# Compression in two column halves, a 128-row gate-bias product, and one score product for both groups

### What is the reference?

```python
def compress_blocks(x, pos_emb, w1, w2):       # sparse attention, once for keys, once for values
    ...                                        # 15 blocks of 32 tokens, stride 16, for each of 2 groups
    return jax.nn.silu(flat @ w1) @ w2         # w1: 2048 x 256, w2: 256 x 64

k_cmp = rmsnorm(compress_blocks(k_cmp_in, cmp_pos[0], cmp_w1[0], cmp_w2[0]), k_norms[0])
v_cmp = compress_blocks(v_cmp_in, cmp_pos[1], cmp_w1[1], cmp_w2[1])
...
s_c = jnp.einsum('bqgrd,bngd->bgrqn', qb, k_cmp) * scale + bias_c    # 8 heads in 2 groups, 15 blocks
...
g = jax.nn.sigmoid(gate_logits + b_gate[layer])                      # 3 x 1024 columns
merged = g[:, :, 0] * y_sb + g[:, :, 1] * y_nsa + g[:, :, 2] * y_mla
```

### What does the change do?

The keys' compression products go to columns 0 to 46 of the array and rows 0 to 46 of the bank, the values' to columns 64 to 110 and rows 64 to 110, both over columns 0 to 255 of the bank and in turns. They are read out as 111 rows of 256 and turned by two transposes of 111 rows in place of four of 47. The bias operands have 128 rows, those past the 44 in use zero, in place of 44. The compressed scores take one product per pair of heads, whose moving operand holds both groups' 16 columns, so four per token tile in place of eight.

```diff
@@ -235,8 +235,8 @@
         posT = sb("posT", [P, 4, 16])
         mla_gain = sb("mla_gain", [P, DEPTH, 2, MQ])
         trig = sb("trig", [P, 2, NT, 16])
-        bgate = sb("bgate", [BGATE_LO + 12, 512], F32R)
-        gate_row = sb("gate_row", [BGATE_LO + 12, 12], F32R)
+        bgate = sb("bgate", [P, 512], F32R)
+        gate_row = sb("gate_row", [P, 12], F32R)
         bgate_in = proj[0:12, 1, IN_COLS - 512:IN_COLS]
         router = sb("router", [P, KD, N_EXPERTS])
         table = sb("table", [64, 8])
@@ -257,7 +257,7 @@
         early = yT[:, :, :].rearrange("p a b -> p (a b)")
         ch_raw, ch, ce = (early[:, o:o + 4 * n].rearrange("p (f n) -> p f n", f=4) for o, n in ((0, 48), (192, 30), (312, 30)))
         ckv_c = cmp_x[0:16, 1, 0:2, :].rearrange("p g (f d) -> p (g f) d", f=2)
-        c1_rows = early[0:CMP_ROWS, 1024:1536]
+        c1_rows = early[0:64 + CMP_ROWS, 1024:1280]
         csq = early[0:16, 512:640].rearrange("p (g d) -> p g d", g=2)
         kcT = sb("kcT", [P, 2, 16])
 
@@ -708,9 +708,10 @@
                     act_e.wait_ge(*((head_sums, NT * L + NT) if t == 0 else (mla_sums, NT * L + 1)))
                     act(tmp[:, 0:768], mqk[:, t, :, :].rearrange("p h d -> p (h d)"), ACT.Square).then_inc(mla_sq, 1)
                 key = (L, "c1")
-                read_out(key, c1_rows, ps[0:CMP_ROWS, bank(key), :])
+                read_out(key, c1_rows, ps[0:64 + CMP_ROWS, bank(key), 0:256])
                 key = (L, "c1t")
-                read_out(key, ch_raw[:, :, 0:CMP_ROWS], ps[:, bank(key), 0:192].rearrange("p (f n) -> p f n", f=4)[:, :, 0:CMP_ROWS])
+                read_out(key, ch_raw.rearrange("p (k h) n -> p k h n", k=2)[:, :, :, 0:CMP_ROWS],
+                         ps[:, bank(key), 0:256].rearrange("p (h k n) -> p k h n", h=2, k=2)[:, :, :, 0:CMP_ROWS])
                 act_e.wait_ge(ch_ready, L + 1)
                 act(ce[:, :, :], ch[:, :, :], ACT.Exp, scale=-1.0).then_inc(ch_exp, 1)
                 projection_out(L, 7, 0)
@@ -978,11 +979,10 @@
                 V.tensor_copy(posT[:, :, :].rearrange("p a b -> p (a b)"), ps[:, 6, P:P + 64])
                 dve.wait_ge(setup_pe, 3)
                 V.tensor_copy(rvec, ps[0:8, 7, :]).then_inc(setup_dve, 1)
-                link(V.tensor_scalar(bgate[:, :], ones[0:BGATE_LO + 12, 0:1].to_broadcast([BGATE_LO + 12, 512]), 0.0, None, ALU.mult))
+                link(V.tensor_scalar(bgate[:, :], ones[:, 0:1].to_broadcast([P, 512]), 0.0, None, ALU.mult))
                 link(V.tensor_copy(bgate[0:12, :], bgate_in))
                 V.tensor_tensor(bgate[BGATE_LO:BGATE_LO + 12, :], bgate_in, bgate[0:12, :].bitcast(F32), ALU.subtract)
-                V.tensor_tensor(gate_row[:, :], ident[0:BGATE_LO + 12, 0:12], ident[0:BGATE_LO + 12, BGATE_LO:BGATE_LO + 12],
-                                ALU.add).then_inc(bgate_ready, 1)
+                V.tensor_tensor(gate_row[:, :], ident[:, 0:12], ident[:, BGATE_LO:BGATE_LO + 12], ALU.add).then_inc(bgate_ready, 1)
 
             def head_sums_of(L, t):
                 dve.wait_ge(head_sq, 2 * (NT * L + t) + 2)
@@ -1523,7 +1523,7 @@
             def add_gate_bias(L, c, b):
 
                 row = 6 * L + c - N_MIX_CHUNKS
-                return mm(b, gate_row[:, row:row + 1].to_broadcast([BGATE_LO + 12, P]), bgate[:, :], start=False, stop=True)
+                return mm(b, gate_row[:, row:row + 1].to_broadcast([P, P]), bgate[:, :], start=False, stop=True)
 
             def project_split(L, c):
 
@@ -1592,10 +1592,11 @@
                     bank_read(pe, (L, "xt", t, 2))
                 for kv in range(2):
                     weights_landed(pe, (L, "w1", kv))
-                    w1 = slot_view(slot_of((L, "w1", kv)), 16, 256)
-                    for c in range(16):
-                        ins = mm(ps[0:CMP_ROWS, bank(key), 256 * kv:256 * kv + 256], cmp_tokens[:, kv, c:c + 8 * (CMP_ROWS - 1) + 1:8],
-                                 w1[:, c, :], start=(c == 0), stop=(c == 15))
+                w1 = [slot_view(slot_of((L, "w1", kv)), 16, 256) for kv in range(2)]
+                for c in range(16):
+                    for kv in range(2):
+                        ins = mm(ps[64 * kv:64 * kv + CMP_ROWS, bank(key), 0:256], cmp_tokens[:, kv, c:c + 8 * (CMP_ROWS - 1) + 1:8],
+                                 w1[kv][:, c, :], start=(c == 0), stop=(c == 15))
                 done(ins, key)
 
             def compress_turn(L):
@@ -1603,9 +1604,9 @@
                 bank_read(pe, (L, "c1"))
                 key = (L, "c1t")
                 bank_taken_over(pe, key)
-                for f in range(4):
-                    ins = turn(ps[:, bank(key), 48 * f:48 * f + CMP_ROWS], c1_rows[:, P * f:P * f + P],
-                               ident[0:CMP_ROWS, 0:CMP_ROWS])
+                n = 64 + CMP_ROWS
+                for hc in range(2):
+                    ins = turn(ps[:, bank(key), P * hc:P * hc + n], c1_rows[:, P * hc:P * hc + P], ident[0:n, 0:n])
                 done(ins, key)
 
             def compress_out(L):
@@ -1750,10 +1751,9 @@
                 for i in range(NT):
                     key = (L, "sc", i)
                     bank_taken_over(pe, key)
-                    for h in range(8):
-                        g, r = h // 4, h % 4
-                        ins = mm(ps[:, bank(key), 16 * h:16 * h + N_CMP], xT[:, 4 + r, P * i:P * i + P],
-                                 kcT[:, g, 0:N_CMP], start=True, stop=True)
+                    both = ps[:, bank(key), 0:P].rearrange("p (g r n) -> p r g n", g=2, r=4)
+                    for r in range(4):
+                        ins = mm(both[:, r], xT[:, 4 + r, P * i:P * i + P], kcT[:, :, :], start=True, stop=True)
                     done(ins, key)
                 pe.wait_ge(stick_w, L + 1)
                 for hp in range(2):
```

### What does the profiler show before the change?

One profiled execution on the slowest core, in us unless ns is written; L12 is line 12 of the kernel. 1 busy time (PEld: TensorE's weight loads), 2 busy tenths in 40 slices (PEclk: granted clock), 3 DMA queues, 4 the chain that ended last, 5 costly groups with the idle time before them and its releaser, 6 DMA issues.

```text
span 1876.3 us, 20725 instructions
## 1 busy us (share of the span) xinstructions
PE 1798.9 (96%) x8016; PEld 1369.8 (73%) x8016; DVE 1304.4 (70%) x1240; ACT 1017.2 (54%) x943; POOL 37.6 (2%) x68
## 2 busy tenths in 40 slices
PE   7999998999899999989999999999999999999997
PEld 5755546888777555578878878778788788788786
DVE  5645445454456444568888878888788898788886
ACT  3413343434344333347767667667677677676674
POOL 1100000000001000000000000000000000000000
PEclk9999999999999999989999999999999999999999
DMA  8425216554433351369989979989899899899890
GB/s 282 153 90 179 90 45 223 180 180 140 152 132 126 125 166 45 137 250 354 377 300 366 367 277 359 351 320 369 298 357 365 308 361 364 294 362 365 306 364 27
DMA packets 202604, 464.76 MB, mean 248 GB/s; under 512 B 6765, under 2 KB 20691, under 8 KB 202504
## 3 DMA queue, kind: packets, MB, share of 16 engines
q1 hardware_dynamic: 201348, 461.71, 68.6%
q10 hardware_dynamic: 1156, 1.61, 0.3%
HBM read 462.24 MB, written 1.06 MB: 247 GB/s over the span
## 4 chain that ended last, share of the span: by engine, by line
PE 84%; DVE 7%; issue 3%; ACT 3%; DMA 1%; POOL 1%; DVEq 0%; ACTq 0%; SPq 0%
PE ps L1876 55%; PE ps L1519 7%; PE ps L1547 5%; PE ps L1807 3%; PE ps L1554 2%; ACT w_hi L854 2%; PE ps L1980 2%; PE ps L1889 1%; PE ps L1679 1%; PE ps L1636 1%; PE ps L1949 1%; PE ps L1647 1%; PE ps L1682 1%; DVE hT L1318 1%; DVE w_lo L1336 1%
## 5 line engine op out<-in xcount | busy, mean ns | idle before, releaser
L1336 DVE TENSOR_TENSOR w_lo<-arena,w_hi 128x2048 fp32r<-128x2048 f32 (+1 forms) x345 | 782.6, 2272 | 206.5 <-ACT w_hi L854 205.6
L854 ACT CAST w_hi<-arena 128x2048 fp32r<-128x2048 f32 (+1 forms) x345 | 653.8, 1896 | 264.7 <-PE ps L1876 264.7
L1876 PE MATMUL ps<-w_hi,e_hi 128*128 128x512 f32 x896 | 359.4, 401 | 6.8 <-issue 5.3
L1876 PE MATMUL ps<-w_hi,e_lo 128*128 128x512 f32 x896 | 351.8, 393 | 0.0
L1876 PE MATMUL ps<-w_lo,e_hi 128*128 128x512 f32 x896 | 241.9, 392 | 0.0
L1876 PEld LDWEIGHTS ps<-w_hi,e_hi 128*128 128x128 f32 x896 | 168.7, 188 | 45.9 <-issue 9.5
L1876 PEld LDWEIGHTS ps<-w_lo,e_hi 128*128 128x128 f32 x896 | 168.8, 188 | 37.5
L1876 PEld LDWEIGHTS ps<-w_hi,e_lo 128*128 128x128 f32 x896 | 168.7, 188 | 36.2 <-issue 1.0
L1876 PE MATMUL ps<-w_hi,a_hi 128*128 128x512 f32 x536 | 168.9, 396 | 3.2 <-DVE a_lo L1310 3.2
L1876 PE MATMUL ps<-w_hi,a_lo 128*128 128x512 f32 x536 | 167.6, 394 | 0.0
L1876 PE MATMUL ps<-w_lo,a_hi 128*128 128x512 f32 x536 | 143.1, 392 | 0.0
(11 more groups left out here) (298 smaller groups left out, 1999.4 us busy)
## 6 DMA issues: line engine op xcount, KB each, us to landing
arena<-in_moe_w_gate_dram SPq DMA_DIRECT2D x56, 2048.0 KB, 10.2
arena<-in_moe_w_up_dram SPq DMA_DIRECT2D x56, 2048.0 KB, 10.4
arena<-in_moe_w_down_dram SPq DMA_DIRECT2D x56, 2048.0 KB, 9.6
arena<-in_w_in_dram SPq DMA_DIRECT2D x20, 2048.0 KB, 9.5
arena<-in_dense_w_gate_dram SPq DMA_DIRECT2D x5, 2048.0 KB, 8.2
arena<-in_dense_w_up_dram SPq DMA_DIRECT2D x5, 2048.0 KB, 7.8
arena<-in_dense_w_down_dram SPq DMA_DIRECT2D x5, 2048.0 KB, 7.8
arena<-in_nsa_cmp_w_dram SPq DMA_DIRECT2D x4, 2048.0 KB, 8.4
```

The source lines that it names most:

```text
L854: nc.scalar.copy(w_hi[q % SPLIT_BUFS][:, 0:w], src[:, w * half:w * half + w]).then_inc(hi_ready, 1)
L1336: V.tensor_tensor(w_lo[q % SPLIT_BUFS][:, 0:w], src[:, w * half:w * half + w], w_hi[q % SPLIT_BUFS][:, 0:w].bitcast(F32), ALU.subtract).th ...
L1876: ins = mm(out_, lhs, rhs, start=(opening and k == 0 and n == 0), stop=(closing and k == rows - 1 and n == len(which) - 1))
```

### What were the times without the change?

| what | value |
|---|---|
| median of 3 runs (lowest to highest) | 1874.04 us (1873.92 to 1875.36) |
| profiled execution, its span | 1876.3 us |
| TensorE products busy | 1798.9 us (96%), 8016 instructions |
| weight loads / VectorE / ScalarE busy | 1369.8 / 1304.4 / 1017.2 us |
| TensorE's share of the chain that ended last | 84% |
| compression's hidden products, 128 x 47 by 128 x 256 | 64 instructions in each layer, median 379 ns |
| gate-bias products, 44 x 128 by 44 x 512 | 24 instructions, median 497 ns |
| compressed scores, 128 x 128 by 128 x 15 | 32 instructions in each layer, median 262 ns |

### What happened to the run time?

The edit saved 0.89% of the run time.

The kernel with the change takes 1857.13 us (median of 4 runs, 1855.94 to 1857.58), the kernel before 1873.98 us in the same session. The ratio is 0.9911, 95% interval 0.9897 to 0.9925: 16.7 us faster (14.1 to 19.3). The profiled executions lie 20.5 us apart, 1876.3 and 1855.8 us. That is more than the medians, because the one profiled before was a long one: 22 more runs of the kernel before gave 1867.88 to 1877.30 us, median 1872.23, and the longest span among them was 1875.5 us.

What follows compares the result with a forecast made beforehand. TensorE was taken to bound the mixers nearly everywhere except right behind compression, where it waits for VectorE. Savings of 4.4 + 1.7 + 2.3 = 8.4 us against 1874.0 gave 1865.6 us, between 1861.0 and 1871.5.

Steps and rivals of the forecast that it cites:

- The compressed scores: Score products bound by loading weights: half as many save 1.7 us in layer 0 and 2.3 in layer 1.
- three parts of the mixers: Compression, almost nothing gained; bias product, 4.4 us; compressed scores, 1.7 us in layer 0 and 2.3 in layer 1.
- The bias product: Gate chain: 0.43 us against 0.23 at full height; 0.20 us read as row-shape price, 24 products, 4.4 us saved.
- a few tenths: Behind the compressed scores: less time in narrow products should shorten the clock dip by this much.
- Compression: 14.06 us in each layer may overlap to 7 to 9; the 5 to 7 us become idle time, almost none gained.
- moves that dip rather than adds a second: Gate projection behind compression, already at clock 0.50: longer idle ahead only shifts the dip, 1 us either way.
- The strongest way to the other side: Bias excess unrelated to rows, idle keeps clock low through z and gate chunk, 4 us each layer: 1878; slower 0.04.

### Why the prediction missed half of the gain

The kernel became 16.7 us faster (14.1 to 19.3); 8.4 us were forecast, with a range that began at 1861.0, 3.9 us above the measured 1857.1. The direction was right, the sum was not. Its largest fault is a term that it did not have, worth 6.8 us in the traces; three terms that it had were also mis-sized.

**Left out: the expert loop's jumps, 6.8 us.** The prediction summed three parts of the mixers and took the rest of the kernel as unchanged, because no line of it was. But the change shortens TensorE's program by 72 instructions ahead of the loop over the expert pairs, and so moves the loop within the instruction stream. In the kernel before, TensorE stalled after each of the three jumps back, 1.6 to 2.1 us at the first product ("issue", a wait for nothing that the profile shows), and after the first of them it also ran the next products at a granted clock of about 0.5 for 2.5 us. Measured between the same product on both sides of the jump, that is 8.2 us in all; after the change it is 1.4 us. Two things show it to be the length and not the execution. The unchanged kernel profiled again lost 8.2 us, and one with only the bias rows changed, of the same length, lost 8.1. And the whole change with 36 idle transposes and their weight loads put back ahead of the loop lost 7.8 us, fetched 75 instruction packets as before in place of 71, and gained 11.8 us instead of 16.7. Programs shorter by 8, 64 and 72 instructions lost 4.7, 1.9 to 2.6 and 1.4 us.

That what TensorE waits for is the fetch of instructions shows jump by jump. Eight traces hold 24 jumps. At fourteen of them the instruction queue brought two packets between the start of the eight products ahead of the jump and the first product behind it, and the jump cost 1.8 to 4.0 us; at the other ten it was one packet, and the jump cost 0.3 to 1.0 us. At those ten the first product started 1.60 to 1.69 us after the packet's end, and at the fourteen never less than 1.7 us after the later packet's end. The kernel with compression alone has both kinds, one packet at its first jump (0.6 us) and two at the others (2.2 and 1.9 us), so the packets at the jump decide and not the whole count of 75 or 71. What the remaining 1.6 us behind a packet's end are spent on, no trace shows. The Trainium skill, "Runtime: NRT & Kernel Launch", section "Instruction fetch mechanics", says that instructions come in blocks of 16 KiB and that a taken branch to a block outside the window makes the sequencer wait for its fetch. The traces agree: a packet of that queue is 1.23 MB / 75 = 16 KB, the fetches come right behind the jump, and the four packets fewer are all missing from the first jump on, none ahead of it (36 in both kernels).

**The bias product: right in kind, too small in size.** The prediction read 0.20 us as the price of changing the array's row shape and summed 24 of them to 4.4 us. With 128 rows alone the kernel was 6.6 us faster (4.3 to 8.8). The term counted only the product's own excess, 0.43 against 0.23 us. A 44-row product among 128-row ones changes the shape twice, and the second payment lay in the neighbours: four one-pass products that follow a bias product went from 1.12 to 0.93 us, so there the 44 rows cost 0.38 us. Among two-pass products it was less: in the attention stretch of layer 0 five of them gave back 1.37 us (81.56 to 80.19 us), 0.27 each, and 24 at 0.27 us would make 6.5 us. The Trainium skill, "TensorEngine Tiling (Array Packing)", section "Key Properties", says that a change of tiling mode drains the engine. The traces agree in that there is a cost at the product and behind it; what the engine does in that time they do not show. That the 44 rows and not something else about that product were the cause is shown by the run that changed only them.

**The compressed scores: 4.0 us forecast, 5.5 found.** Half as many products took half the time, as said: 1.8 us less in layer 0, and in layer 1 2.3 us less, with a wait of 0.40 us for the exponential behind them. Under-sized was what was put at "a few tenths", the clock. With the old scores the work in or right behind them ran at half rate in five of eight layers traced (in layer 0 of the first trace at a granted clock of 0.50, which is the lower of its two levels, 1.2 and 2.4 GHz), and the stretch from the first score product to the first late gate product took 5.6 to 8.5 us, 6.9 on average. With the new ones that happened in none of the eight traced (granted clock 1.00 at the same place), and the stretch took 3.85 us in layer 0 and 4.40 in layer 1 every time, 2.7 us less on average in each layer. With the scores alone changed the kernel was 11.8 us faster (8.8 to 15.0), which is these 5.5 us and 6.3 us less at the jumps.

**Compression: right that nothing is gained by the overlap, wrong on the clock.** The two column halves did run together, 14.06 to 7.16 us for the same 64 instructions, and all of it became waiting: TensorE stood 7.0 us for VectorE's head norms in place of 1.6, and the stretch from the last latent product to the third score product lasted 17.72 us before and after. The Trainium skill, "TensorEngine Tiling (Array Packing)", section "Key Properties", says that tiles on different columns run in parallel; the 14.06 and 7.16 us agree. The prediction said that the long wait "moves that dip rather than adds a second", at 1 us either way. That rested on layer 0 of one execution, at a granted clock of 0.50 right behind the short wait, and took that dip as always there. It was not: take the stretch from the third score product to the end of the gate chunk, with 0.6 us added back for the kernels whose bias products have 128 rows. Of ten traced layers with the short wait, five ran it at the full clock, in 16.3 us, and the other five took 17.9 to 19.6. All six with a wait of 5 to 7 us dipped, and took 18.2 to 19.2. The averages are 17.3 and 18.9 us, so about 1.6 us more in each layer, 3.1 us in all; with this spread and so few layers the size is rough. Compression alone made no difference in time (ratio 1.0007, 0.9996 to 1.0018), which fits: the 3.5 us that it saved at the jumps are about what the lower clock took. Open is what it does in company: without it the change gained 12.6 us (9.0 to 16.1), with it 16.7 (14.1 to 19.3), where the traces would have it the other way by 2 us (3.1 of clock less 1.2 saved at the jumps).

The strongest way to the other side that it named was a bias product bound by something else together with a wait that costs 4 us of clock in each layer. The first half did not come; of the second 1.6 us in each layer did.

The parts: 6.8 us at the jumps, 6.6 from the bias rows, 5.5 from the scores, less 3.1 of clock behind compression, make 15.8 us, within the measured interval. The jumps and the bias rows are the two largest, and too close to rank. The bias rows are measured in time; the other parts are read from traces of single executions.

### What carries over to other kernels?

A change that adds or drops instructions ahead of a loop also moves the loop in the instruction stream: compare the distance of one fixed instruction across the jump and within a turn, in both traces, before explaining a gain by what was edited, count the instruction packets right behind the jump, and test it with idle instructions that restore the old length. A product whose row shape differs from its neighbours' can be paid for behind it as well as at it, so its price is read from the neighbours too. Speeding up an engine that waits anyway can cost time through its clock, and thinning out narrow products can win it back. A clock dip seen in one execution need not be in the next: look at the same stretch in several before building a forecast on it.

### What did the runs show that was not expected?

- A jump back in TensorE's program cost between 0.3 and 4.0 us in the same loop, by where the loop began: 8 instructions less ahead of it took the first jump from 132.39 to 129.03 us between the marked products.
- Idle time is not free to TensorE: with a wait of 1.6 us behind compression the work that followed ran at the full clock in five of ten layers, with 5 to 7 us in none of six, and took about 1.6 us more on average.
- The first product behind a jump started 1.60 to 1.69 us after the last instruction packet's end at all ten jumps that fetched one packet.
- The kernel before varies by 9.4 us from run to run (1867.88 to 1877.30 us) on one chip. Part of it is where the clock falls: from the compressed scores of layer 1 to the first late gate product it took 8.5 us in one traced execution and 6.8 us in the next.
